# Moving z and the normalised half through DRAM, and issuing silu one chunk later, in the convolution layer of an 8-core trunk step

## The diff under test

z is written with its 8 leading columns (the halo) in the row, stored to DRAM with one DMA per half tile and loaded into `ZR` with another; the 16 small DMAs are gone, and so is the copy of the halo between halves of `ZR`. The normalised half goes to `BBC` by one store and one load per half of its channels, the first of them issued before the layer norm's last steps. `ln_gen` issues the silu of a chunk after the subtraction and multiplication of the next one. `norm_task` issues its second step (ACT) later by the number of temporaries less one, and the FFN norms of layer 0 get two temporaries in place of one. The load of X for tile 2 is issued before the pw1 steps of tile 1, `c_gen` of the first half starts earlier, constants are loaded later. The norm of the sample tile stands beside pw2 of tile 2, and its first FFN unit behind tile 2 of the FFN. SBUF addresses move to fit.

```diff
+        def fin(c):
             tp, tb = TM[c % len(TM)]
-            stt(tp, T.xc[c], dercol(l, dj, c), RSTD, ALU.mult, ALU.mult, [T.xb[c], B_DER[l][dj], B_RSTD], [tb])
             ho, hi = H[:, c, :], tp
             if chunks:
                 ho = ho.rearrange("p (n q s) -> p q n s", n=4, q=4)
                 hi = hi.rearrange("p (q n s) -> p q n s", n=4, q=4)
             act(ho, hi, AF.Identity, [tb, B_MOD[l][jsh]], [B_H[c]], bias=modcol(l, jsh, c))
-            yield
+        lag = len(TM) - 1
+        for c in range(KC):
+            tp, tb = TM[c % len(TM)]
+            stt(tp, T.xc[c], dercol(l, dj, c), RSTD, ALU.mult, ALU.mult, [T.xb[c], B_DER[l][dj], B_RSTD], [tb])
+            if c >= lag:
+                fin(c - lag)
+            yield
+        for c in range(KC - lag, KC):
+            fin(c)
 
     def norm_sample(T, l, which, Hd, B_Hd, RSTD, B_RSTD, TMPF, B_TMPF):
...
+                             mid=((lambda part, u=u: ffn_sample(l, u, samp, st, part)) if i == (2 if u == 0 and done else 1) else None),
                              release=(lastu and i == NTI - 1))
                 it += 1
                 if i == 1 and u < len(ada):
...
-        SGb = [place("SG", KBX(16 + 2 * i), [128, NT]) for i in range(2)]
-        ZT, B_ZT = place("ZT", KBX(20), [128, KC, 4, 128], BF16, parts=2)
+        SGb = [place("SG", KBX(16), [128, NT])]
+        ZT, b_ = place("ZT", KBX(20), [128, 4, KC, 136], BF16)
...
-        v_, b_ = place("ZR", KBX(28), [128, 32, 264], BF16, parts=2)
...
+            ZR.append(v_)
+            sub = b_.split(4)
+            B_ZR.append([sub[0:2], sub[2:4]])
+        place_zr(0)
+        ZD = [nc.dram_tensor("scr_z%d" % t, [128, 4, KC, 136], BF16, kind="Internal").ap() for t in range(NTI)]
+        BD = [nc.dram_tensor("scr_b%d" % k, [128, 4, 1024], BF16, kind="Internal").ap() for k in range(4)]
+        U = [place("U", KBX(62.5 + 2.25 * i), [128, 9, 32, 4], BF16) for i in range(4)]
...
         WDW = PP[:, o_w:o_w + 248].rearrange("p (c k) -> p c k", c=KC)
-        B_HALO = [[Buf("HALO", B_ZR[0][k].r) for k in range(2)]]
...
             BA, B_BA = HB[T.idx]
-            h, s0 = T.idx // 2, 8 + 128 * (T.idx % 2)
+            h, tb = T.idx // 2, T.idx % 2
             for j in range(KC):
+                if j % 4 == 0 and T.idx > 0:
+                    cp(ZT[:, :, j:j + 4, 0:8], ZT[:, :, j:j + 4, 128:136], [B_ZT[j // 4]], [B_ZT[j // 4]])
                 bk = []
...
-                SG, B_SG = SGb[j % 2]
+                SG, B_SG = SGb[0]
                 act(SG, PS[:, bb, :], AF.Tanh, [B_PS[bb], B_HB1], [B_SG], bias=HB1[:, j:j + 1], scale=0.5)
                 ts(SG, SG, 0.5, ALU.mult, [B_SG], [B_SG], s2=0.5, op1=ALU.add)
...
                 if j % 4 == 3:
-                    c0 = j - 3
-                    Zv = ZR[h].rearrange("p (c b) s -> p c b s", b=4)
-                    S.dma_group('sp', [(Zv[q * 32:(q + 1) * 32, c0:c0 + 4, b4, s0:s0 + 128],
-                                        ZT[b4 * 32:(b4 + 1) * 32, c0:c0 + 4, q, :])
-                                       for q in range(4) for b4 in range(4)],
-                                reads=[B_ZT[j // 4]], writes=[B_ZR[h][j // 4]])
+                    k = j // 4
+                    zd = ZD[T.idx][:, :, 4 * k:4 * k + 4, :]
+                    b_zd = Buf("zd")
+                    S.dma('sp', zd.rearrange("p q c s -> p q (c s)"),
+                          ZT[:, :, 4 * k:4 * k + 4, :].rearrange("p q c s -> p q (c s)"), reads=[B_ZT[k]], writes=[b_zd])
+                    src = ZD[T.idx].rearrange("(b i) q c s -> (i q) b c s", b=4)[:, :, 4 * k:4 * k + 4, :]
+                    S.dma('sp', ZR[h][:, tb, :, 4 * k:4 * k + 4, :].rearrange("p b c s -> p b (c s)"),
+                          src.rearrange("p b c s -> p b (c s)"), reads=[b_zd], writes=[B_ZR[h][tb][k]])
                 yield
...
                 mm_multi([(PS[:, b, 256 * i:256 * i + 256],
-                           [(ub[i][0][:, d].rearrange("p i q -> p (i q)"), ZR[h][:, 2 * p + i, 8 - d:264 - d])
+                           [(ub[i][0][:, d].rearrange("p i q -> p (i q)"), ZR[h][:, :, 2 * bb + i, c, 8 - d:136 - d])
                             for d in range(9)]) for i in range(2)],
...
             ta, tb = pt[2 * h], pt[2 * h + 1]
+
+            def silu(c):
+                Yv = X[:, c, h * 1024:(h + 1) * 1024].rearrange("p (b s) -> p b s", b=4)
+                bx = [ta.xb[c], tb.xb[c]]
+                for b4 in range(4):
+                    g = 4 * c + b4
+                    act(R_[:, b4, c, :], Yv[:, b4, :], AF.Silu, bx + [B_PP], [B_R[c // 4]],
+                        bias=ppc('lnbr', g), scale=ppc('lngr', g))
+                if h == 1 and c % 4 == 3:
+                    back(1, c // 4)
+                if c % 2 == 1:
+                    S.dma('sp', X[:, c - 1:c + 1, h * 1024:(h + 1) * 1024], xp_d[:, c - 1:c + 1, h * 1024:(h + 1) * 1024],
+                          writes=ta.xb[c - 1:c + 1] + tb.xb[c - 1:c + 1])
             for c in range(KC):
                 Yv = X[:, c, h * 1024:(h + 1) * 1024].rearrange("p (b s) -> p b s", b=4)
                 bx = [ta.xb[c], tb.xb[c]]
                 tt(Yv, Yv, MEAN.unsqueeze(1).broadcast_to([128, 4, 256]), ALU.subtract, bx + [B_MEAN], bx)
                 tt(Yv, Yv, RS.unsqueeze(1).broadcast_to([128, 4, 256]), ALU.mult, bx + [B_RS], bx)
-                for b4 in range(4):
-                    g = 4 * c + b4
-                    act(R_[:, g, :], Yv[:, b4, :], AF.Silu, bx + [B_PP], [B_R[c // 4]],
-                        bias=ppc('lnbr', g), scale=ppc('lngr', g))
-                if c % 2 == 1:
-                    S.dma('sp', X[:, c - 1:c + 1, h * 1024:(h + 1) * 1024], xp_d[:, c - 1:c + 1, h * 1024:(h + 1) * 1024],
-                          writes=ta.xb[c - 1:c + 1] + tb.xb[c - 1:c + 1])
+                if c > 0:
+                    silu(c - 1)
                 yield
+            silu(KC - 1)
...
         BBC = {}
 
-        def back(h):
+        def back(h, k):
             R_, B_R = BBR[h]
-            C_, B_C = place("BBC", KBX(0 if h == 0 else 28), [128, KC, 4, 256], BF16, parts=2)
-            BBC[h] = (C_, B_C)
-            Rv = R_.rearrange("p (c b) s -> p c b s", b=4)
-            for k in range(2):
-                S.dma_group('sp', [(C_[b4 * 32:(b4 + 1) * 32, 4 * k:4 * k + 4, q, :], Rv[q:128:4, 4 * k:4 * k + 4, b4, :])
-                                   for q in range(4) for b4 in range(4)], reads=[B_R[k]], writes=[B_C[k]])
+            if h not in BBC:
+                C_, b_ = place("BBC", KBX(0 if h == 0 else 28.5), [128, 4, KC, 256], BF16)
+                BBC[h] = (C_, b_.split(2))
+            C_, B_C = BBC[h]
+            bd = BD[2 * h + k]
+            b_bd = Buf("bd")
+            S.dma('sp', bd.rearrange("(b i) q m -> (i q) b m", b=4),
+                  R_[:, :, 4 * k:4 * k + 4, :].rearrange("p b c s -> p b (c s)"), reads=[B_R[k]], writes=[b_bd])
+            S.dma('sp', C_[:, :, 4 * k:4 * k + 4, :].rearrange("p q c s -> p q (c s)"), bd, reads=[b_bd], writes=[B_C[k]])
+
+        TTP = []
 
         def e_gen(T):
             C_, B_C = BBC[T.idx // 2]
+            TT2 = [place("TT", KBX(78.5 + 2 * i), [128, NT]) for i in range(2)] if T.idx % 2 == 0 else TTP[0]
...
-        CTXb = place("CTXF", KBX(44.5), [128, KC, NS, CTX])
+        S.dma('sp', pt[2].x3, xp_d[:, :, 2 * NT:3 * NT], writes=B_X[2])
+        steps(b1, 4)
+        CTXb = place("CTXF", KBX(45.5), [128, KC, NS, CTX])
...
+        for i in range(2):
+            YB.append(place("YB", KBX(71.5 + 2 * i), [128, NT], BF16))
+            YQ.append(place("YQ", KBX(72.5 + 2 * i), [128, NT], BF16))
+        c0 = c_gen(0)
         for j in range(4):
             steps(b1, 1)
             steps(sg, 1)
...
         steps(b3, 1)
+        for h in range(4):
+            AR.release(('pw1', h))
+        back(0, 0)
         for _ in ln0:
             pass
-        for h in range(4):
-            AR.release(('pw1', h))
-        back(0)
+        back(0, 1)
         S.dma('sp', csp_d[:, :, :], ZL[:, :, :], reads=[B_ZL])
...
-        def tmps(a=73, b=75):
-            if a not in nt2:
-                nt2[a] = (place("fRS", KBX(a), [128, NT]), [place("fTM", KBX(b), [128, NT])])
-            return nt2[a]
+        def tmps(a=74.5, b=(76.5, 82.5)):
+            k = (a,) + b
+            if k not in nt2:
+                nt2[k] = (place("fRS", KBX(a), [128, NT]), [place("fTM", KBX(x), [128, NT]) for x in b])
+            return nt2[k]
         e0, e1 = e_gen(pt[0]), e_gen(pt[1])
         for k in range(5):
...
-        F = ffn_setup(61, 65, 69, 71, 78.25, 60.5)
+        HFS, B_HFS = place("HFS", KBX(84.5), [128, KC, NS], BF16)
+        HFV[samp.idx] = (HFS, B_HFS)
+        T3S, B_T3S = place("T3S", KBX(61.5), [128, KC, NS])
+
+        def ffn_sample_norm():
+            RSs = ST2[:, 0:NS]
+            act(HFS, samp.x3, AF.Square, samp.xb, [B_HFS])
+            yield
+            yield
+            b = ps_next()
```

(132 more changed lines are left out.)

4 lines of the change are left out of this document (1 added, 3 removed).

## What the kernel has to compute

```python
def conv_module(h, ctx, w_pw1, b_pw1, w_dw, b_dw, ln_g, ln_b, w_pw2, b_pw2):
    a = h @ w_pw1 + b_pw1                                   # (B, T, 2D)
    z = a[..., :D_MODEL] * jax.nn.sigmoid(a[..., D_MODEL:])  # GLU -> (B, T, D)
    full = jnp.concatenate([ctx.astype(z.dtype), z], axis=1)  # (B, CTX+T, D)
    y = lax.conv_general_dilated(
        full, w_dw[:, None, :].astype(full.dtype), window_strides=(1,), padding='VALID',
        dimension_numbers=('NWC', 'WIO', 'NWC'), feature_group_count=D_MODEL) + b_dw
    y = jax.nn.silu(layernorm(y, ln_g, ln_b))
    out = y @ w_pw2 + b_pw2
    return out, full[:, -CONV_CTX:, :]
...
        h = modulate(rmsnorm(x, norm_mix_g[i]), sh1, sc1)
...
        x = x + g1[:, None, :] * out
        h = modulate(rmsnorm(x, norm_ffn_g[i]), sh2, sc2)
        x = x + g2[:, None, :] * swiglu(h, ffn_w_gate[i], ffn_w_up[i], ffn_w_down[i])
```

## The kernel as it stood

| | |
|---|---|
| time, median of 3 runs (lowest, highest) | 2106.65 us (2104.33, 2314.34) |
| profiled execution, its own time; span of its slowest core | 2109.71 us; 2108.2 us |
| spans of the 8 cores | 2088.5 to 2108.2 us |
| PE (TensorE matmul) busy | 1722.3 us, 82% |
| DVE (VectorE) busy | 999.2 us, 47% |
| ACT (ScalarE) busy | 593.2 us, 28% |
| 264 to 316 us: PE, DVE, ACT busy; granted clock | 42.32, 27.97, 22.76 us; 0.94 |
| 316 to 369 us | 23.67, 25.61, 20.67 us; 0.66 |
| 422 to 475 us | 34.27, 29.91, 24.40 us; 0.83 |
| 475 to 527 us | 11.43, 24.54, 26.04 us; 0.57 |
| 738 to 1000 us | 258.84, 119.66, 33.62 us; 0.99 |
| DMA issues ZR<-ZT, until 720 us | 128 of 32 KB, median 2.8 us to landing |
| DMA issues BBC<-BBR, until 720 us | 64 of 64 KB, median 2.3 us to landing |

### Its profile

How to read it: one execution, slowest core, us unless ns; L and a number is a source line. 1 busy time by engine, 2 the same in 40 slices (tenths; PEclk the granted TensorE clock), 3 DMA queues, 4 the chain that set the end, 5 groups by cost and what they waited for, 6 DMA issues and landing times.

```text
span 2108.2 us, 28074 instructions; the slowest of 8 cores (2088.5 to 2108.2 us)
## 1 busy us (share of the span) xinstructions
PE 1722.3 (82%) x10144; PEld 814.7 (39%) x10144; DVE 999.2 (47%) x1688; ACT 593.2 (28%) x833; POOL 84.4 (4%) x112
## 2 busy tenths in 40 slices
PE   1475884962959999999877789798878999999985
PEld 0133542520424444444333334343433444444442
DVE  1226554454343344543555555565454434354356
ACT  1324443445341101112422233242444111111142
POOL 1000000000000000000000000000000000000000
PEclk8688996985989999999988899999999999999998
DMA  9844388102044134513062664145432212033013
GB/s 163 137 117 77 51 134 170 46 20 86 16 59 66 21 51 67 82 24 61 1 120 31 126 124 125 60 121 100 148 94 38 32 30 30 1 65 56 1 43 119
DMA packets 121579, 153.48 MB, mean 73 GB/s; under 512 B 22336, under 2 KB 99904, under 8 KB 117186
## 3 DMA queue, kind: packets, MB, share of 16 engines
q0 software_dynamic: 79696, 104.48, 28.3%
q1 hardware_dynamic: 41748, 47.22, 7.7%
HBM read 205.42 MB, written 19.07 MB: 106 GB/s over the span
## 4 chain that ended last, share of the span: by engine, by line
PE 61%; DVE 13%; ACT 10%; issue 7%; DMA 5%; SPq 3%; DVEq 0%; ACTq 0%; POOL 0%; POOLq 0%
PE PS L437 57%; PE PS L446 4%; SPq L169 3%; ACT HF L458 2%; DMA Wada<-w_ada 2%; ACT L458 2%; DVE X L462 1%; DMA Wpw<-w_pw 1%; DVE gTM L474 1%; ACT BBR L458 1%; DVE fRS L480 1%; DVE gRS L480 1%; DVE X L474 1%; DVE ST L1319 1%; DVE fTM L474 1%
## 5 line engine op out<-in xcount | busy, mean ns | idle before, releaser
L437 PE MATMUL PS<-HF,Wg 128*128 128x512 bf16 x1408 | 342.0, 387 | 22.7 <-ACT HF L458 21.9
L437 PE MATMUL PS<-HID,Wd 128*128 128x512 bf16 x1408 | 321.5, 385 | 21.5 <-DVE HID L462 20.1
L437 PE MATMUL PS<-HF,Wu 128*128 128x512 bf16 x1408 | 335.9, 382 | 0.0
L462 DVE TENSOR_TENSOR HID<-SGT,PS 128x512 bf16<-128x512 f32 x176 | 120.8, 687 | 419.9 <-PE PS L437 378.4
L474 DVE SCALAR_TENSOR_TENSOR X<-PS,MOD,X 128x512 f32<-128x512 f32 x384 | 261.8, 744 | 110.2 <-PE PS L437 110.2
L458 ACT ACTIVATE SGT<-PS 128x512 f32<-128x512 f32 x176 | 104.7, 596 | 686.7 <-PE PS L437 636.3
L437 PEld LDWEIGHTS PS<-HF,Wg 128*128 128x128 bf16 x1408 | 138.6, 99 | 192.6 <-issue 34.9
L437 PEld LDWEIGHTS PS<-HID,Wd 128*128 128x128 bf16 x1408 | 137.7, 99 | 194.2 <-issue 38.8
L437 PEld LDWEIGHTS PS<-HF,Wu 128*128 128x128 bf16 x1408 | 138.8, 99 | 170.4 <-issue 7.8
L437 PE MATMUL PS<-HB,Wpw 128*128 128x512 bf16 x512 | 123.9, 402 | 43.5 <-DMA Wpw<-w_pw 20.6
L437 PE MATMUL PS<-Wv,H 128*128 128x512 bf16 x512 | 132.4, 405 | 21.7 <-DVE MOD L462 16.3
(11 more groups left out here) (179 smaller groups left out, 1463.5 us busy)
## 6 DMA issues: line engine op xcount, KB each, us to landing
Wada<-w_ada POOLq DMA_DIRECT2D x24, 1024.0 KB, 10.8
Wgu<-scr_wu POOLq DMA_DIRECT2D x12, 1024.0 KB, 5.3
Wgo<-scr_wo POOLq DMA_DIRECT2D x12, 1024.0 KB, 5.1
X<-xp SPq DMA_DIRECT2D x10, 1024.0 KB, 7.0
Wg<-w_gate POOLq DMA_DIRECT2D x10, 1024.0 KB, 10.3
Wu<-w_up POOLq DMA_DIRECT2D x10, 1024.0 KB, 11.8
Wd<-w_down POOLq DMA_DIRECT2D x10, 1024.0 KB, 10.5
yp<-X SPq DMA_DIRECT2D x16, 512.0 KB, 2.9
```

Source lines behind the costliest of these rows:

```text
L437: ins = pe.matmul(out, lhsT=l, rhs=r, start=(first and i == 0), stop=(last and i == n - 1))
L462: return S.comp('dve', lambda v, o=out, a=in0, b=in1, op=op: v.tensor_tensor(out=o, in0=a, in1=b, op=op), reads, writes)
```

## Expected

PE, nearly always busy from about 700 us, waits for DVE, ACT and SyncE's queue between 130 and 640 us, where the change acts. Terms 20 + 10 + 10 + 15 + 12 = 67 us gave 2040 us, range 2005 to 2078.

## Measured

The kernel now needs 3.5% less time.

The changed kernel takes 2034.85 us (median of 4 runs, lowest 2031.92, highest 2205.48) against 2108.26 us for the kernel before in the same comparison. The ratio is 0.9653, 95% interval 0.9627 to 0.9679: 73 us less.

The account below looks back on a forecast made before the run.

Parts of the forecast that it names:

- the start: Around 160 us the convolution waits 18.5 us for U; fewer issues and an earlier start give 12 us.
- the step beside pw1: Beside the last pw1 tile, silu issued one chunk later cuts a step from 7.41 to 4.8 us, 20 us over 8 steps.
- the FFN stage: From pw2 to layer 0's last FFN norm: 10 us from later silu, 15 us from two temporaries in the norms.
- the transfers: Between last z and pw2, replacing SyncE's small DMAs, issued from 338.5 us with the landing at 372.6, saves 10 us.
- The layer norm beside the first FFN unit: The same silu loop sits there and ends in PE's 31.4 us wait; silu later gives 10 us.
- a second temporary in the norms: Chunk spacing falls from 1.67 to near 0.85 us, 6.5 us in each of about three exposed norms; 15 us counted.
- The move of the sample norm: Does not remove most of PE's 31.4 us wait under its name, which is DVE and ACT work of tile 1.
- Its strongest way to the slower side: SyncE's in-order queue blocks at loads awaiting stores: 12 transfers lose 72 us against 67 gained, near 2112 us; no separate chance.

## Review

### Why the prediction was right, and which of its terms were not

The measured 2034.85 us lies 5 us from the predicted 2040 (67 us of gain). The side and the place were right: all of the gain was made before the last FFN norm of layer 0, the stages up to there are 79.9 us shorter by the medians of the cores, and the 1470 us behind them kept it all. The terms were less good than their sum, and one had the wrong sign: the start, the step beside pw1 and the FFN stage gave 46 us more than their terms, the transfers 33 us less. That the sum came so close is in part luck.

**The main cause** is that two loops between ACT and DVE were broken; each is worth near 30 of the 73 us. The first is the silu: with it alone put back in its own step the changed kernel took 2063.45 us, 29.8 more, and given alone to the kernel before the later silu took off 29.8 us. ACT works its queue in order, so a silu that waits for the layer norm on DVE holds up the tanh or silu behind it, which DVE waits for in turn. Issued one chunk later its input is mostly ready: ACT's idle time ahead of silu is 9.5 us against 57.4. The second is the norm, whose chunks DVE writes to a temporary that ACT must have read before DVE can write it again: with one temporary put back in place of two (and their lag) the kernel took 2062.04 us, 28.4 more.

**The step beside pw1**, which the prediction saw held up by silu, was put at 4.8 us from 7.41, worth 20 us. It is 4.26 us on average over three steps, and the stage is 25.9 us shorter; the later silu alone takes 23.6 us off it in the kernel before. The reading (7.41 us per step with DVE and ACT each busy half of the time is a loop, not a load) was right.

**The layer norm beside the first FFN unit** was given 10 us for the silu and 15 us for a second temporary in the norms; the stage lost 53.6 us. The later silu alone takes 21.1 us off it in the kernel before (260.3 to 239.2 us). With one temporary put back in the changed kernel it is 233.7 us, so all the other parts take off another 5.5, and the second temporary 27.0 (to 206.7). The silu was undersized in itself: it is worth 21.1 to 26.8 us here, the first given alone to the kernel before, the second put back alone in the changed one. For the temporaries the prediction multiplied 6.5 us by three norms and then counted 15; all four norms became shorter, by 7.1, 3.8, 6.7 and 6.6 us. Its 6.5 was right by luck: it took the spacing of the chunks to fall from 1.67 to 0.85 us, and over the third norm it fell from 2.4 to 1.4, since ACT and DVE do other work between the chunks. The move of the sample norm was given nothing, because PE's wait of 31.4 us under its name was read as work on tile 1. The runs agree as far as they go: with the later silu alone 25.0 us of that wait remain, and for the move together with all other parts only 5.5 us of the stage are left. The move was not tried alone.

**The start**, where the convolution waited for U behind a late load of X and a norm, was given 12 us and is worth 23.3. With the load of X and the start of the convolution put back in their old order, 17.4 of them are lost by the median of the cores (11.3 us of the time). The rest may lie with the transfers: small DMAs put back cost 6.0 us there.

**The transfers** are the step that failed. The prediction saw SyncE issue small DMAs for 32 us, took that issue time for the cost, and forecast 10 us of gain. The stage from the last z to pw2 became 22.9 us longer, and with small SBUF-to-SBUF DMAs in the new layouts the kernel took 2014.78 us, 18.9 less. The 22.9 us are three parts. The later silu alone lengthened the stage by 13.2 us (36.0 to 49.2), with no transfer through DRAM. With all the rest of the change (new layouts, a first part sent back before the layer norm's end) but small DMAs it is 37.9 us, 11.3 less; that is about the gain that was forecast, without DRAM. The way through DRAM adds 21.0, to 58.9. The prediction counted the instructions saved and set too little against the order of the new transfers: each load must wait on SyncE for its store to land, and the next store stands behind it. Its strongest way to the slower side named this queue, with 72 us; some 20 were real. The store of the last z took 25.8 us where the quickest took 3.4. At that time the DMA engines are full (share 1.06 to 1.16 in each 10 us from 260 to 310 us), and the faster steps put the reloads of 1 MB of X into less time. With the four reloads moved behind the transfers the longest store of z took 11.0 us on the same core, and the stage was 13.0 us shorter, of which the next one gave back 5.4. Small DMAs with the reloads moved as well were not tried.

The Trainium skill, page "DMA: Bandwidth & Descriptors", section "Two DMAs through the same engine are not ordered", says that a dependent DMA must be issued after a wait on the first one's semaphore. The kernel is built so, and its trace shows the price: SyncE waited 61.3 us in 8 waits for z's stores and 33.3 us in 4 for those of the normalised half. No run left the wait out, so none shows that it is needed. The same page, section "Why small descriptors are slow (HBM only)", says that transfers from SBUF to SBUF do not suffer the penalty of small pieces. No run here varied the size of a piece by itself, so none shows it.

In sum: the silu, the temporaries, the start order and the transfers, each put back alone, move the time by +29.8, +28.4, +11.3 and −18.9 us, 50.6 together. The change gave 73.0. The rest, 22 us, was not tracked to one part; the parts do not add up exactly. The wait for the transfers hid 18.3 us of what putting back the silu cost ahead of it, and the slowest core is not the same one in each run.

### What to carry to other kernels

If the time of a step is the sum of its instructions on two engines and neither is busy much over half of it, look for a consumer that is issued in the same step as its producer in an in-order queue, and move it one step back with a second buffer. A group of many small SBUF-to-SBUF DMAs that follow each other without a wait beat two large ones through DRAM here, where the load waits for its store: count dependent landings, at the length that they have when the DMA engines are full, not issue instructions. When a stage gets faster, ask which loads its steps start, and put those behind the transfers that the next stage needs.

### What the runs showed of the hardware

On core 3 a store of 544 KB from SBUF to DRAM landed in 3.4 us at best and in 25.8 us when two 1 MB loads on the same queue and weight loads on another stood around it; moved clear of the reloads, the longest took 11.0 us. Reading two pieces of 128 elements per instruction in place of one of 256 (the new rows of 136 with their halo) cost the convolution matmuls nothing: their median on core 3 is 272 ns against 273 ns before.
